# Expert gate and up weights in whole 2 MB pieces of one matrix, eight neighbouring rows per partition

### Which function is being tuned?

```python
# x: (1, 256, 2048); w_gate, w_up: (4, 8, 2048, 512); w_down: (4, 8, 512, 2048)
y = jnp.zeros_like(x)
for g in range(N_GROUPS):
    h = jax.nn.silu(jnp.einsum("btd,edf->btef", x, w_gate[g])) * jnp.einsum("btd,edf->btef", x, w_up[g])
    y = y + jnp.einsum("btef,efd->btd", h * w_full[:, :, g, :, None], w_down[g])   # w_full is zero for experts not chosen
```

### What does the change do?

The four gate-and-up pieces of an expert become gate rows, up rows, gate rows, up rows: piece 0 holds eight neighbouring rows per partition of gate (the first half of the partition's sixteen), piece 1 the same of up, pieces 2 and 3 the second half. A run is 16 KB, and each piece is one transfer of 2 MB. Down keeps its 8 KB rows, with one transfer per piece. TensorE reads gate and up from two neighbouring slots and waits for both ahead of the first quarter that needs them; `piece_used` is counted behind the second and fourth quarter and behind the first piece of down, so two slots of gate and up come free together. The order of the token's features is changed to match (`k` of 16 in place of 4 by 4). The first four pieces are loaded early in whole pieces.

```diff
-KP = KD // GU_PIECES
+KP = KD // QUARTERS
+KH = KD // 2
+FREED = 3
-        w_gate_v = io["exp_w_gate"].rearrange("l g e (q p k) f -> (l g e) q p k f", p=P, k=KP)
-        w_up_v = io["exp_w_up"].rearrange("l g e (q p k) f -> (l g e) q p k f", p=P, k=KP)
-        w_down_v = io["exp_w_down"].rearrange("l g e (h c p) d -> (l g e) h c p d", p=P, c=2)
-        gu_slot = [ring[:, s, :].rearrange("p (w k f) -> p w k f", w=2, k=KP) for s in range(RING)]
+        w_gate_v = io["exp_w_gate"].rearrange("l g e (p h k) f -> (l g e) h p k f", h=2, k=KH)
+        w_up_v = io["exp_w_up"].rearrange("l g e (p h k) f -> (l g e) h p k f", h=2, k=KH)
+        w_down_v = io["exp_w_down"].rearrange("l g e (h c p) d -> (l g e) h p c d", p=P, c=2)
+        gu_slot = [ring[:, s, :].rearrange("p (k f) -> p k f", k=KH) for s in range(RING)]
+        gu_half = {s: ring[:, s:s + 2, :].rearrange("p w (k f) -> p w k f", k=KH) for s in range(0, RING, 2)}
-            return v.rearrange("p (q m k) -> p q m k", q=GU_PIECES, k=KP)
+            return v.rearrange("p (m k) -> p m k", k=KD)
             def load(s, j, expert):
-                for half in range(2):
-                    if j < GU_PIECES:
-                        load_gu(s, j, expert, half)
-                    else:
-                        load_down(s, j - GU_PIECES, expert, half)
+                view, at = ((w_gate_v, w_up_v)[j % 2], j // 2) if j < GU_PIECES else (w_down_v, j - GU_PIECES)
+                src = view[expert, at] if isinstance(expert, int) else view[bass.ds(expert, 1), at].rearrange("o p k f -> (o p) k f")
+                sp.dma_start((gu_slot if j < GU_PIECES else down_slot)[s], src).then_inc(arrived[s], 16)
-                if n >= 2:
-                    for half in range(n - 2, n - 1 if n < OUT_CHUNKS - 1 else early_halves):
-                        load_gu(FIRST_SLOT + half // 2, half // 2, 0, half % 2)
+                for j in {3: (0,), 5: (1,), 7: (2, 3)}.get(n, ()):
+                    load(FIRST_SLOT + j, j, 0)
-                            sp.wait_ge(piece_used, (PIECES - 1) * before_x + before_j + 1)
+                            sp.wait_ge(piece_used, FREED * before_x + before_j // 2 + 1)
-                            ins = mm(out_[b * slots:(b + 1) * slots, 0:2 * F // n], xg[:, kk, cols], gu_slot[slot][:, :, k, of], kk == 0, kk == KD - 1)
+                            ins = mm(out_[b * slots:(b + 1) * slots, 0:2 * F // n], xg[:, kk, cols], gu_half[slot][:, :, kh, of], kk == 0, kk == KD - 1)
-                    pe.wait_ge(arrived[s], 32 * (k // RING + 1))
+                    pe.wait_ge(arrived[s], 16 * (k // RING + 1))
                 for q in range(GU_PIECES):
-                    s = here(q)
+                    if q % 2 == 0:
+                        s = here(q)
+                        here(q + 1)
-                    gate_up(s, q, lane, slots, gu_out(x, slots)).then_inc(piece_used, 1)
+                    ins = gate_up(s, q, lane, slots, gu_out(x, slots))
+                    if q % 2:
+                        ins.then_inc(piece_used, 1)
```

More of the change, by code:

```diff
@@ L61 @@
 GU_PIECES = 4
+QUARTERS = 4
 DOWN_PIECES = 2
-KP = KD // GU_PIECES
+KP = KD // QUARTERS
+KH = KD // 2
+FREED = 3
 PIECES = GU_PIECES + DOWN_PIECES
-QUARTERS = 4
 ROUNDS = 8
@@ L380, in by_piece_row @@
         def by_piece_row(v):
-            return v.rearrange("p (q m k) -> p q m k", q=GU_PIECES, k=KP)
+            return v.rearrange("p (m k) -> p m k", k=KD)
         def by_piece_step(v):
-            return v.rearrange("p (q k m) -> p q m k", q=GU_PIECES, k=KP)
+            return v.rearrange("p (k m) -> p m k", k=KD)
         def gu_out(x, slots):
@@ L410, in _ @@
                 load_chunk(i, w_in_v[:, :, c:c + CHUNK])
[L412 to L421, removed]
-            def load(s, j, expert):
-                for half in range(2):
-                    if j < GU_PIECES:
-                        load_gu(s, j, expert, half)
-                    else:
-                        load_down(s, j - GU_PIECES, expert, half)
-            early_halves = 2 * (RING - MIX_SLOTS)
+            def load(s, j, expert):
+                view, at = ((w_gate_v, w_up_v)[j % 2], j // 2) if j < GU_PIECES else (w_down_v, j - GU_PIECES)
+                src = view[expert, at] if isinstance(expert, int) else view[bass.ds(expert, 1), at].rearrange("o p k f -> (o p) k f")
+                sp.dma_start((gu_slot if j < GU_PIECES else down_slot)[s], src).then_inc(arrived[s], 16)
             for n in range(OUT_CHUNKS):
@@ L478, in load_item @@
                     load(s, j, expert)
-            sp.wait_ge(piece_used, (PIECES - 1) * (EXPERTS - 1))
+            sp.wait_ge(piece_used, FREED * (EXPERTS - 1))
             sp.dma_start(gain2, io["ln2_g"][0].partition_broadcast(P)).then_inc(gain_here[2], 16)
@@ L794, in _ @@
                     take_place(x + 1)
-                act.wait_ge(piece_used, (PIECES - 1) * x + GU_PIECES)
+                act.wait_ge(piece_used, FREED * x + 2)
                 nc.scalar.activation(sig[:, 0:width], gu_out(x, slots)[:, 0:width], ACT.Silu).then_inc(silu_done, 1)
@@ L1522, in gate_up @@
                     kk = q * KP + k
+                    kh = kk % KH
                     for b in range(n):
@@ L1525, in gate_up @@
                         if n > 1:
-                            ins = mm(out_[b * slots:(b + 1) * slots, 0:2 * F // n], xg[:, kk, cols], gu_slot[slot][:, :, k, of], kk == 0, kk == KD - 1)
+                            ins = mm(out_[b * slots:(b + 1) * slots, 0:2 * F // n], xg[:, kk, cols], gu_half[slot][:, :, kh, of], kk == 0, kk == KD - 1)
                         else:
                             for w in range(2):
-                                ins = mm(out_[:, w * F:(w + 1) * F], xg[:, kk, cols], gu_slot[slot][:, w, k, :], kk == 0, kk == KD - 1)
+                                ins = mm(out_[:, w * F:(w + 1) * F], xg[:, kk, cols], gu_half[slot][:, w, kh, :], kk == 0, kk == KD - 1)
                 return ins
@@ L1628, in here @@
                     s = ITEM_SLOTS[j]
-                    pe.wait_ge(arrived[s], i * 32 + 32 * (PIECES * EXPERTS // RING + 1))
+                    pe.wait_ge(arrived[s], i * 16 + 16 * (PIECES * EXPERTS // RING + 1))
                     return s
-                for q in range(GU_PIECES):
-                    ins = gate_up(here(q), q, 0, SLOTS, psum[:, 0, :])
+                for q in range(QUARTERS):
+                    if q % 2 == 0:
+                        s = here(q)
+                        here(q + 1)
+                    ins = gate_up(s, q, 0, SLOTS, psum[:, 0, :])
                 ins.then_inc(i_gu, 1)
```

### Where does the old version spend its time?

How to read it: one execution, slowest core, us unless ns; L and a number is a source line. 1 busy time by engine, 2 the same in 40 slices (tenths; PEclk the granted TensorE clock), 3 DMA queues, 4 the chain that set the end, 5 groups by cost and what they waited for, 6 DMA issues and landing times.

```text
span 1387.6 us, 19750 instructions
## 1 busy us (share of the span) xinstructions
PE 1076.0 (78%) x8444; PEld 645.1 (46%) x8444; DVE 521.3 (38%) x940; ACT 255.2 (18%) x370; POOL 273.5 (20%) x91
## 2 busy tenths in 40 slices
PE   3899987899759857899678966676689967896661
PEld 2899976899733422454242422232245424242220
DVE  7897898711562352112211221211211321122116
ACT  4334545723300100101010100000010101010001
POOL 6588744578730000000000000000000000000002
PEclk8899988999969969999999998888799999999886
DMA  9355533298719969999999999999999999999992
GB/s 272 122 183 183 182 122 122 64 327 280 300 57 375 407 254 421 421 421 421 421 419 422 422 420 420 421 421 420 421 421 420 414 422 421 420 421 421 421 413 95
DMA packets 107459, 465.86 MB, mean 336 GB/s; under 512 B 7015, under 2 KB 56615, under 8 KB 57063
## 3 DMA queue, kind: packets, MB, share of 16 engines
q1 hardware_dynamic: 105840, 459.30, 82.7%
q0 software_dynamic: 960, 5.03, 1.0%
q10 hardware_dynamic: 567, 0.21, 0.1%
HBM read 462.42 MB, written 2.10 MB: 335 GB/s over the span
## 4 chain that ended last, share of the span: by engine, by line
PE 35%; SPq 33%; DVE 13%; DMA 12%; issue 3%; ACT 2%; POOL 1%; DVEq 0%; ACTq 0%
PE psum L1324 34%; SPq L416 22%; SPq L421 11%; DMA ring<-in_exp_w_down 6%; DMA ring<-in_exp_w_up 4%; DVE psum L953 2%; DVE act_lo L904 1%; DMA w_raw<-in_w_out 1%; POOL w_lo L545 1%; DVE region L1195 1%; DVE scratch L948 1%; DVE act_lo L1008 1%; ACT w_hi L619 1%; DVE scratch L953 1%; DVE scratch L993 1%
## 5 line engine op out<-in xcount | busy, mean ns | idle before, releaser
L1324 PE MATMUL psum<-ring,turned 128*32 128x256 f32 (+2 forms) x3584 | 366.9, 460 | 112.2 <-DMA ring<-in_exp_w_up 104.3
L1195 DVE TENSOR_TENSOR region<-region,psum 128x512 f32<-128x512 f32 x256 | 160.3, 682 | 550.0 <-PE psum L1324 550.0
L1324 PEld LDWEIGHTS psum<-ring,turned 128*32 128x32 f32 (+2 forms) x3584 | 150.7, 126 | 327.3 <-DMA ring<-in_exp_w_up 155.0
L545 POOL TENSOR_TENSOR w_lo<-w_raw,w_hi 128x2048 fp32r<-128x2048 f32 x48 | 222.7, 4647 | 107.7 <-ACT w_hi L619 107.5
L1324 PE MATMUL psum<-ring,rows 128*32 128x512 f32 (+2 forms) x1024 | 185.4, 692 | 51.8 <-DMA ring<-in_exp_w_down 47.9
L580 POOL TENSOR_TENSOR region<-region,ring 128x1152 f32<-128x1152 f32 x1 | 3.2, 3200 | 981.0 <-ACT region L843 981.0
L1324 PEld LDWEIGHTS psum<-ring,rows 128*32 128x32 f32 (+2 forms) x1024 | 49.0, 129 | 154.9 <-issue 99.3
L619 ACT CAST w_hi<-w_raw 128x2048 fp32r<-128x2048 f32 x48 | 91.1, 1903 | 152.4 <-PE psum L1324 144.1
L1324 PE MATMUL psum<-rows,turned 32*128 32x512 f32 (+2 forms) x512 | 101.2, 651 | 0.8 <-ACT rows L806 0.8
L1324 PEld LDWEIGHTS psum<-turned,scaling 128*128 128x128 f32 x704 | 83.9, 195 | 31.3 <-issue 22.8
L1324 PE MATMUL psum<-turned,scaling 128*128 128x128 f32 x704 | 91.1, 284 | 5.9 <-ACT turned L780 4.7
(11 more groups left out here) (206 smaller groups left out, 754.2 us busy)
## 6 DMA issues: line engine op xcount, KB each, us to landing
ring<-in_exp_w_gate SPq DMA_DIRECT2D x128, 1024.0 KB, 24.7
ring<-in_exp_w_up SPq DMA_DIRECT2D x128, 1024.0 KB, 27.0
ring<-in_exp_w_down SPq DMA_DIRECT2D x128, 1024.0 KB, 25.8
w_raw<-in_w_in SPq DMA_DIRECT2D x16, 2048.0 KB, 8.8
w_raw<-in_w_out SPq DMA_DIRECT2D x8, 2048.0 KB, 8.9
rows<-in_x SPq DMA_DIRECT2D x2, 1024.0 KB, 6.3
scratch<-in_ln_in_g POOLq DMA_DIRECT2D x1, 1024.0 KB, 9.7
scratch<-in_ln_in_b POOLq DMA_DIRECT2D x1, 1024.0 KB, 12.6
```

The lines of the kernel that those rows point to most:

```text
L545: nc.gpsimd.tensor_tensor(split_part(w_lo, j), raw_part(j), split_part(w_hi, j), ALU.subtract).then_inc(w_lo_ready, 1)
L1195: V.tensor_tensor(dst, dst, psum[:, bank, :], ALU.add).then_inc(added, 1)
L1324: return nc.tensor.matmul(dst, lhs, rhs, start=first, stop=last)
```

### What were the times without the change?

| what | value |
|---|---|
| median of 3 runs | 1386.62 us (1382.96 to 1390.03) |
| the profiled execution, own time | 1389.36 us |
| its span in the profile | 1387.6 us |
| PE busy | 1076.0 us (78%) |
| DVE busy | 521.3 us (38%) |
| data moved | 465.86 MB, mean 336 GB/s |
| chain that ended last | PE 35%, SPq 33%, DVE 13%, DMA 12% |

### What was expected?

The prediction took the DMA engines as the limit from about 520 to 1355 us. It summed -7 + 3 + 2 = -2 us, took -4 us with some gain from fewer transfers, and gave 1383 us, range 1370 to 1397 us.

### Did it help?

The edit hardly moved the run time (+0.41%).

The changed kernel took 1392.94 us (median of 9 runs, 1391.03 to 1394.13) against 1387.43 us (9 runs) for the kernel before: a ratio of 1.0041, 95% interval 1.0029 to 1.0053, so 5.5 us or 0.4% slower. The forecast was 1383 us: the time lies inside the stated range of 1370 to 1397 us, but on the slower side of the kernel before, where the forecast was on the faster.

A forecast was written before the change was run, and what follows sets the result against it.

The forecast's parts named there:

- From about 520 us the DMA engines are the limit: Stream from about 520 to 1355 us: DMA busy share 1.01 at 421 GB/s, TensorE busy 152 of 200 us.
- Rate: Gate and up loads: one 16 KB packet for two of 8 KB saves about 8 ns in 629, about 7 us gained.
- Some gain from half as many transfers: Weight loads: half as many transfers bring some gain, moving the sum from -2 us to the -4 us taken.
- The item count: While VectorE counts items: third quarter's piece not free before the stop, 5 us of transfers, about 2 regained, 3 us lost.
- The wide experts: At the two 128-column experts: the stream just did not run dry; later freeing may empty it about 1 us each.
- The strongest way to the other side: Packets' rate stays at 421 GB/s, each 128-column expert starves the stream for 4 us; with the 3 us, about 1398 us.
- the last down piece ends the stage as before: End of the stage: the last down piece still ends it, with no change counted in the sum.

### Why was the prediction wrong?

The forecast was 1383 us, 4 us faster; the kernel took 1392.94 us, 5.5 us slower than the one before (1387.43 us). The cause is the pair rules: TensorE waits for two pieces, and two slots come free together. With these two rules alone, on the old layout and old transfers, the kernel took 1401.55 us against 1388.73 us, a loss of 12.8 us; the 16 KB runs gave back about 7 us of it. Most of the loss appears at the two 128-column ("wide") experts. There TensorE is the slower side (53 us for an expert whose weights load in about 30), and the kernel before had only 4.5 us of slack left (least time from issue to landing 9.2 us, against 4.7 us for a load into an empty queue). The pair rules make the reloads later than that, and the stream of weights runs dry there: 391 and 364 GB/s over 55 us, where the full stream is 425.

- **"From about 520 us the DMA engines are the limit"**: right, except at the wide experts. The full stream went at 421 GB/s before and 425 GB/s after.
- **Rate, "about 7 us gained" by one packet of 16 KB for two of 8 KB**: right. Undoing the run length alone (8 KB runs in the same 2 MB transfers) brought the stream back from 425 to 421 GB/s and the time from 1392.94 to 1401.35 us; against the kernel before, run beside each, that is 5.5 and 12.6 us slower, so 7.1 us. Worked out for gate and up alone, with down still at 421 GB/s, 425 GB/s in all means 427 GB/s for the 16 KB runs: 614 ns a packet against 2 x 311, or 9 ns saved where 8 were forecast. The Trainium skill, "DMA: Bandwidth & Descriptors", section "Why small descriptors are slow (HBM only)", puts a fixed overhead of about 3 cycles on each packet and 32 bytes of descriptor on each DMA operation. The direction agrees with this trace; the 9 ns measured here include whatever else a packet costs.
- **"Some gain from half as many transfers"**, put at 2 us: wrong, it is nothing. 1401.35 us with 192 transfers of 2 MB and 1401.55 us with 384 of 1 MB, under the same waits. Before, SyncE's issuing held 33% of the chain of waits and after 0%; its going brought nothing, so it was no cost of its own. It fits a queue that held SyncE up (2.1 us to issue an up load then, 0.4 us after).
- **The item count, "3 us lost"**: right in kind and about in size. In the kernel before with both pair rules the stretch around the count (404 to 532 us) fell from 335 to 321 GB/s, (335 - 321) x 128 / 421 = 4.3 us. In the changed kernel it fell to 328 GB/s: 2.1 us in the same way, or 3.1 us when each kernel is held against its own full rate.
- **The wide experts, "later freeing may empty it for about 1 us each"**: the step that failed. In the changed kernel they are short by 4.4 us and 7.9 us, about 12 us in place of 2. The sum counted the freeing alone. TensorE's wait for the second piece of a pair was left out, as if waiting cost nothing when loads are the limit, and so was the late stream that both rules bring to the wide experts. On the old layout the first wide expert began at 578.9 us, with the waiting alone at 581.6, with the freeing alone at 581.2, and with both at 586.2 us; in the changed kernel it began at 583.4 us. Alone the waiting costs only 1.8 us and the freeing 4.4 us, but both draw on the same slack, and together they cost 12.8 us. The waiting has a second price that the sum did not have: where TensorE had stood for 3.2 us ahead of the second wide expert, its granted clock was 0.50 for some 3 us and the first 16 multiplications took 8.80 in place of 7.13 us.
- **"The strongest way to the other side", 1398 us at an unchanged rate and 4 us for each wide expert**: the right mechanism and nearly its size. With the rate unchanged (8 KB runs) it was 1401.4 us, and the gain in rate took about half of that loss back. It was not taken as the forecast.

By the rows, -7.7 us of rate (4 of 425 GB/s over the 813 us from 532 to 1345), +2.1 us at the item count and +11.6 us more than before at the wide experts make about +6 us, and the medians say 5.5 us. But the rows are those of two traced runs, and these lie only 3.3 us apart (spans of 1390.9 and 1387.6 us), since the traced run of the kernel before took 1389.36 us, 1.9 us above the median. The last load of weights lands 3.3 us later as well (start us, us from issue to landing; before, then after), and 32.5 us pass behind it in both, so "the last down piece ends the stage as before" was right.

```profile
1325.26 29.83 DMA ring<-in_exp_w_down
```

```profile
1323.91 34.50 DMA ring<-in_exp_w_down
```

So the rows count 2.7 us too much. About 1.5 us of it is at the end of the kernel before, whose stream thins out already in the last 5 us ahead of that landing (360, 270 and 205 GB/s over the three windows of 2 us from 1350 us, against 414, 438 and 414 after). The rest, some 1 us, is of the size of the rounding: GB/s are whole numbers, and half of one is 1 us over the stage.

What stays open is how the loss at a wide expert divides between its own pairs and those of its neighbours in the changed kernel itself. On the old layout, pairs at the two wide experts alone cost 5.1 us and pairs at all the others 8.4 us, with 4.6 us of stream lost at the item count. So the wide experts are where most of the loss appears, but not the only place that causes it. Why the stream of the kernel before thins at its end was not looked into. Smaller pairs on the 16 KB layout were not tried.

### What carries over to other kernels?

Where a ring of buffers runs at the limit of the loads, look for the least time to landing, not the mean: its distance from that of a load into an empty queue is about the slack, here 9.2 - 4.7 = 4.5 us, and every coarser wait or coarser release is to be charged against it at the slowest user of the ring. Where reloads came up to 6.1 us later, the stream fell from 416 to 384 GB/s; where the expert began 2.7 us late, only from 421 to 415. Charge both ends together, since the second delay finds the slack already spent (1.8 and 4.4 us alone, 12.8 us together). A gain in rate of 1% over 800 us is worth 8 us, which two or three such stops undo.

### What did the runs show of the hardware?

- Runs of 8 KB are not yet at the end of the scale: 16 KB runs of HBM reads still raised the stream from 421 to 425 GB/s, with one packet for each run.
- Transfers of 1 MB and 2 MB were equal (1401.55 and 1401.35 us, both at 421 GB/s with many of them under way). The Trainium skill, "DMA: Bandwidth & Descriptors", section "Bandwidth", asks for transfers of at least 1 MiB to reach 75% of the peak; its table was measured on transfers issued from GpSimd, and these are issued from SyncE. Nothing here speaks against that rule, and above it the doubling brought nothing.
- With a full queue, issuing a load took SyncE 2.1 us at the median (up loads of 1 MB in 8 KB runs, kernel before), and the up loads of 2 MB in 16 KB runs took 0.4 us, though the bytes on the way were more: the median time to landing rose from 27.0 to 31.1 us. The up loads of 2 MB in 8 KB runs took 3.6 us to issue. A queue that holds so many runs, and not so many bytes, would fit these three kernels; none was made to test it.
- With the freeing in pairs alone, a 5 us window at the end of a wide expert had a DMA share of 0.99 at only 336 GB/s, against 1.01 at 421; the window ahead of it had 0.93 at 364. The busy share of the DMA engines alone need not show that a stream is thin; the GB/s beside it does.
- A wait for a load can cost TensorE more than its own length. Behind a wait of 3.2 us the granted clock was 0.50 (1.2 GHz) for some 3 us, and 16 multiplications of 512 columns took 8.80 us in place of 7.13. It did not happen every time: with the waiting in pairs alone, a wait of 3.3 us ahead of the first wide expert was followed by 16 such multiplications in 7.10 us.
